# Another order of weight pieces and helpers' work in the step list of an eight-core encoder layer

## Chip, cores and metric

The kernel runs on the 8 cores of one Trainium2 chip; each core runs the same program on its own frames. The metric is the device time of one execution in microseconds, set by the slowest core. Each core has a TensorE (PE in the profile, its weight loads PEld), a VectorE (DVE), a ScalarE (ACT), a GpSimd (POOL) and a SyncE (SP), which here issues all the DMAs.

## The reference

One layer of a hybrid encoder, for 512 frames of a new stream and 64 frames of a running one (1024 cached rows). D is 2048, 8 heads of 128, all in float32:

```
mod = silu(c) @ w_ada + b_ada                  # shift, scale, gate: 3 x 2048
h = rmsnorm(x, norm_g) * (1 + scale) + shift
q, k, v, f, ga, gl, gg, gb, ma, mb = split(h @ w_in)
attn = forgetting_attention(rmsnorm(q), rmsnorm(k), v, log_sigmoid(f + b_f), caches)
y_a = attn * silu(ga)
y_b = silu(layernorm(depthwise31(gl * sigmoid(gg)))) * silu(gb)
out = (sigmoid(ma) * (y_a @ w_oa) + sigmoid(mb) * (y_b @ w_ob)) @ w_out
y = x + gate * out                             # also returned: k, v, log f, last conv rows
```

## The kernel before, in words

Seven cores take 74 frames of the new stream each, with a window of 512 frames that they need as keys; the eighth takes the 64 new frames of the running stream. All weights pass through each core once, 190.62 MB in pieces of mostly 512 KB ([128, 1024] float32), in the order of a list of 338 steps, `STREAM`, that `make_plan` writes. For float32 accuracy each weight and each activation is split in a high and a low part, and three matmuls make one product.

The kinds of pieces: "ada" (modulation, used raw by TensorE), "kv0" (first heads' keys and values), "kv" (one head's keys or values: 24 matmuls of 128 x 512 against all 512 frames), "chunk" (a column piece of q, ga, gl, gg, gb, ma or mb: 512 columns, 2 of 16 row tiles; 8 pieces make a chunk; six matmuls against the core's own frames), "gate" (a row piece of the output gate's weights, no TensorE work: VectorE multiplies it by silu(c) and adds it up, L950), and "pa", "pb", "out" (the output projections, six matmuls a piece). Steps 0 to 79 are the modulation with the first heads' keys and values; the change begins after them. Heads are counted from 0 here.

A piece goes through four engines. SP loads it into one of `RING` = 12 slots once the piece twelve steps before it has been used (L577). ScalarE copies the high part into one of `PARTS` = 8 other slots (L724). VectorE subtracts it, which leaves the low part (L937). TensorE multiplies: L1474 for kv pieces, L1493 for chunks, L1510 for pa and pb, L1524 for out. `AHEAD` says which pieces ScalarE and VectorE prepare in which step.

Beside the pieces there is helpers' work, and the plan gives each of its stages a step on each engine: the engine does the piece of the step (TensorE) or first the stages and then the copies and subtractions (the others). The distances come from `begins(us, n)` and `follows(us, n)`, which count the matmul time of the steps between. Per head these stages stand in a chain: squares of the keys (ScalarE L854; VectorE's low part, L1126), their sum (TensorE L1386), root (ScalarE L860), normed keys (VectorE L1133), joined with former keys from the cache (VectorE L1139), scores (TensorE L1404 to L1407), their maximum (VectorE L1143), exponentials (ScalarE L870), turned probabilities (TensorE L1414), turned values (TensorE L1353, VectorE L1152), values times probabilities (TensorE L1426), attended rows times the gate (VectorE L1167). The former keys of the next head are loaded (L597) once the scores have read the tile. SP does its stages when it has loaded the piece twelve steps on.

GpSimd does the depthwise convolution (31 taps, L694 and L700) in two halves, each begun when the u chunk of its half has been turned and added to the state (L1108). The merge gates (chunks ma, mb) end in sigmoids on ScalarE; the output projections wait for them with the counter `m_ready`. PSUM banks of chunks alternate between two up to the last key/value piece (`TWO_BANKS`) and go round three after it.

The lines of the order before:

```
    for own, (h, v), n in ((("ga", 0), (3, 1), 4), (("gl", 0), (4, 0), 4), (("gg", 0), (4, 1), 4),
                           (("q", 1), (5, 0), 4), (("ga", 1), (5, 1), 4), (("gl", 1), (6, 0), 4),
                           (("gg", 1), (6, 1), 4), (("gb", 0), (7, 0), 4), (("gb", 1), (7, 1), 0)):
        stream += mixed(key_value(h, v), chunk(*own), n)
```

Each line mixes a chunk's 8 pieces with the 2 pieces of a head's keys (v = 0) or values (v = 1) and n gate pieces.

Of the kernel before, what the change touches and what calls it, by code (L numbers as in the profile page):

```python
# [33 lines left out]
KT = D // P  # L34
H = 8
# [34 lines left out]
HC = CW // P  # L70
PIECES = KT // CK
# [24 lines left out]
def make_plan():  # L96
# [33 lines left out]
    for own, (h, v), n in ((("ga", 0), (3, 1), 4), (("gl", 0), (4, 0), 4), (("gg", 0), (4, 1), 4),  # L130
                           (("q", 1), (5, 0), 4), (("ga", 1), (5, 1), 4), (("gl", 1), (6, 0), 4),
                           (("gg", 1), (6, 1), 4), (("gb", 0), (7, 0), 4), (("gb", 1), (7, 1), 0)):
        stream += mixed(key_value(h, v), chunk(*own), n)
    stream += [u for c in range(KT // HC) for name in ("ma", "mb") for u in chunk(name, c)]
# [54 lines left out]
    for name, c in [u[1:3] for u in stream if u[0] == "chunk" and u[3] == 0]:  # L189
        n = where["chunk", name, c, PIECES - 1]  # L190
        if name == "q":
            at("act", n + 1, "q_square", c)
            n = begins(1, n)
            at("dve", n, "q_sums", c)
            n = begins(1, n)
            at("act", n, "q_root", c)
            at("dve", n, "q_norm", c)
            n = follows(10, n)
            pe(n, 0.3, "turn", "q", c)
            at("act", n + 1, "q_cols", c)  # L200
            queries[c] = follows(2.5, n + 1)
# [4 lines left out]
        if name == "gg":  # L206
# [5 lines left out]
            at("act", n + 2, "conv_tail", c)  # L212
# [9 lines left out]
        if name in ("ma", "mb"):  # L222
            at("act", n + 1, "merge_gate", name, c)
# [13 lines left out]
    for t in range(H):  # L237
# [10 lines left out]
        squares = n + 1  # L248
        keep(t + HEADS0, 0, n)
        n = begins(0.5, n)  # L250
# [3 lines left out]
        b = max(follows(6 if t else 3, n), queries[t // HC], bias, follows(2, d + 1))  # L254
        pe(b, 2.3, "scores", t)
        at("sp", b + 1, "past_k", t + 1)
        at("dve", b + 1, "score_max", t)
        e = begins(2, b)
# [9 lines left out]
        pe(n, 0.6, "turn_probs", t)  # L268
        at("act", n + 1, "turned_probs", t)
# [6 lines left out]

    n = max(follows(3, d + 1), where["chunk", "ma", 0, 0])
    pe(n, 0.5, "turn_attended")
    at("act", n + 1, "attended_high")
    at("dve", begins(1, n), "attended_low")  # L280
    n = where["chunk", "ma", 2, 1]
# [77 lines left out]
def build(nc, a, o):  # L359
    ctx = ExitStack()  # L360
    with ctx:
# [875 lines left out]
        def _(pe):  # L1237
# [219 lines left out]
            def piece(n):  # L1457
# [37 lines left out]
                if kind in ("pa", "pb"):  # L1495
# [3 lines left out]
                    if r == 0:  # L1499
                        if j == 0:  # L1500
                            pe.wait_ge(m_ready, 2 * KT // HC - 2 + b)
                            pe.wait_ge(yb_lo_ready if b else ya_lo_ready, 1)
                        if j == 1:
                            pe.wait_ge(m_ready, 2 * KT // HC)
# [150 lines left out]
```

## Time and profile before

| | |
|---|---|
| median of 3 runs | 633.09 us (632.55 to 633.29) |
| time of the profiled execution | 636.94 us |
| its span, slowest core (6) | 635.2 us |
| spans of the other cores | 628.3 to 633.1 us |
| TensorE busy | 590.5 us |
| VectorE busy | 469.9 us |
| ScalarE busy | 368.0 us |
| GpSimd busy | 184.2 us |
| mean DMA rate | 303 GB/s |

The span runs from the first to the last instruction of one core; the execution's own time is 1.7 us longer. The profiled execution is 3.85 us over the median of the runs. Matmuls are pipelined, so their times overlap: the distance from one start to the next is what a matmul costs. In the views, "A <- B" names what ended an idle time of A, and the chain of waits is followed back from the last instruction.

### The profile page before, as it was taken

What the parts mean: (1) busy time and instruction counts of PE and PEld (TensorE: products, weight loads), DVE (VectorE), ACT (ScalarE), POOL (GpSimd) and SP (SyncE); (2) the same over time, 40 slices, a digit from 0 to 9 for tenths busy, and PEclk for the clock granted to TensorE, in tenths of its full rate; (3) what the DMA queues carried; (4) which work ended last, traced back from release to release, by engine and by line L of the source; (5) the groups of instructions that cost most, each with busy time, mean ns of one, the idle gap of its engine ahead of it and who ended that gap; (6) DMA issues with size and microseconds to landing.
All of it is one profiled execution on the core that took longest, in us unless ns stands there. A gap on an engine that the chain in (4) does not pass through costs nothing.

```text
span 635.2 us, 8514 instructions; the slowest of 8 cores (628.3 to 635.2 us)
## 1 busy us (share of the span) xinstructions
PE 590.5 (93%) x3142; PEld 398.2 (63%) x3142; DVE 469.9 (74%) x496; ACT 368.0 (58%) x467; POOL 184.2 (29%) x147
## 2 busy tenths in 40 slices
PE   5359999999999999989999999999999989899986
PEld 4135666667576777757777777776566656556553
DVE  2523333337688867779799986997999978989884
ACT  4423333337657646563754574864966996676762
POOL 2000000000000000089999806999970001100000
PEclk9679999999999999989999999999999989899999
DMA  8999999999999999998999999979999999999993
GB/s 216 316 335 317 328 334 322 329 332 326 322 309 304 227 336 300 308 276 269 281 300 304 322 292 275 333 256 240 327 318 327 338 317 326 309 332 325 338 334 125
DMA packets 56937, 192.53 MB, mean 303 GB/s; under 512 B 9966, under 2 KB 10350, under 8 KB 56383
## 3 DMA queue, kind: packets, MB, share of 16 engines
q1 hardware_dynamic: 56896, 191.99, 95.2%
q8 instruction: 25, 0.41, 0.3%
q14 instruction: 16, 0.13, 0.1%
HBM read 190.62 MB, written 1.34 MB: 302 GB/s over the span
## 4 chain that ended last, share of the span: by engine, by line
PE 58%; DMA 27%; DVE 5%; SPq 4%; ACT 3%; issue 2%; ACTq 0%; DVEq 0%
PE ps L1493 23%; DMA w_raw<-in_w 22%; PE ps L1474 13%; PE ps L1300 5%; DMA past_k<-in_past_k 5%; PE ps L1510 5%; DVE w_lo L937 4%; PE ps L1426 3%; PE ps L1407 2%; PE ps L1524 2%; SPq L628 2%; ACT w_hi L724 2%; PE ps L1271 1%; SPq L577 1%; ACT L715 1%
## 5 line engine op out<-in xcount | busy, mean ns | idle before, releaser
L937 DVE TENSOR_TENSOR w_lo<-w_raw,w_hi 128x1024 fp32r<-128x1024 f32 (+1 forms) x240 | 317.7, 1355 | 73.3 <-ACT w_hi L724 71.8
L724 ACT ACTIVATE w_hi<-w_raw 128x1024 fp32r<-128x1024 f32 (+1 forms) x240 | 245.6, 1048 | 139.3 <-DMA w_raw<-in_w 92.4
L694 POOL TENSOR_TENSOR taps<-ext,conv_w 128x296 f32<-128x296 f32 x62 | 78.4, 1267 | 292.9 <-DVE ext L1108 288.4
L1493 PE MATMUL ps<-w_hi,h_hi 128*74 128x512 f32 (+1 forms) x288 | 117.1, 406 | 3.1 <-DVE w_lo L937 3.0
L1493 PE MATMUL ps<-w_lo,h_hi 128*74 128x512 f32 (+1 forms) x288 | 114.1, 396 | 0.0
L1493 PE MATMUL ps<-w_hi,h_lo 128*74 128x512 f32 (+1 forms) x288 | 113.9, 395 | 0.0
L700 POOL TENSOR_TENSOR acc<-taps,acc 128x296 f32<-128x296 f32 x58 | 94.1, 1623 | 0.0
L1493 PEld LDWEIGHTS ps<-w_hi,h_hi 128*74 128x74 f32 (+1 forms) x288 | 43.3, 150 | 28.5 <-DVE w_lo L937 7.7
L1493 PEld LDWEIGHTS ps<-w_lo,h_hi 128*74 128x74 f32 (+1 forms) x288 | 43.3, 150 | 24.1 <-issue 1.1
L1474 PE MATMUL ps<-h_hi,w_hi 128*128 128x512 f32 x144 | 56.7, 394 | 0.0
L1493 PEld LDWEIGHTS ps<-w_hi,h_lo 128*74 128x74 f32 (+1 forms) x288 | 43.5, 151 | 20.4 <-issue 0.7
L1474 PE MATMUL ps<-h_hi,w_lo 128*128 128x512 f32 x144 | 56.2, 390 | 0.0
L1474 PE MATMUL ps<-h_lo,w_hi 128*128 128x512 f32 x144 | 56.1, 390 | 0.0
L1300 PE MATMUL ps<-h_hi,w_hi 128*128 128x512 f32 x112 | 46.0, 411 | 0.0
L950 DVE SCALAR_TENSOR_TENSOR gate_acc<-w_raw,c_silu,gate_acc 128x1024 f32<-128x1024 f32 x30 | 44.6, 1488 | 0.0
L1271 PE MATMUL ps<-w_raw,c_pad 128*32 128x256 f32 x512 | 36.1, 406 | 8.7 <-DMA w_raw<-in_w 8.6
L1300 PE MATMUL ps<-h_hi,w_lo 128*128 128x512 f32 x112 | 43.9, 392 | 0.0
L1300 PE MATMUL ps<-h_lo,w_hi 128*128 128x512 f32 x112 | 43.8, 391 | 0.0
L979 DVE TENSOR_TENSOR h_lo<-x_t,h_hi 128x512 fp32r<-128x512 f32 x16 | 11.0, 689 | 35.1 <-PE ps L1310 32.7
L762 ACT ACTIVATE x_t<-x_t,shift_s,scale_c 128x448 f32<-128x448 f32 x16 | 12.1, 755 | 39.5 <-DVE scale_c L1001 39.5
L1271 PEld LDWEIGHTS ps<-w_raw,c_pad 128*32 128x32 f32 x512 | 15.1, 116 | 28.8 <-DMA w_raw<-in_w 16.5
L1474 PEld LDWEIGHTS ps<-h_hi,w_hi 128*128 128x128 f32 x144 | 27.1, 188 | 5.8
(196 smaller groups left out, 745.3 us busy)
## 6 DMA issues: line engine op xcount, KB each, us to landing
w_raw<-in_w SPq DMA_DIRECT2D x322, 512.0 KB, 10.2
w_raw<-in_w_kv SPq DMA_DIRECT2D x16, 448.0 KB, 12.3
past_v<-in_past_v SPq DMA_DIRECT2D x8, 576.0 KB, 7.3
x_t<-in_x SPq DMA_DIRECT2D x4, 1024.0 KB, 12.4
past_k<-in_past_k SPq DMA_DIRECT2D x8, 512.0 KB, 10.2
x_own<-in_x_own SPq DMA_DIRECT2D x4, 128.0 KB
out_y<-y_out SPq DMA_DIRECT2D x4, 128.0 KB
ext<-in_state SPq DMA_DIRECT2D x1, 416.0 KB, 10.9
```

Source lines behind the costliest of these rows:

```text
L628: sp.dma_start(dst[:], a[name]).then_inc(const_in, 16)
L694: pool.tensor_tensor(taps[:, w % 2], ext[:, four, w:w + OWN], conv_w[:, four, w:w + 1].broadcast_to([P, HC, OWN]), ALU.mult).then_inc(conv ...
L700: pool.tensor_tensor(acc[:] if w < W else cv[:, four], taps[:, (w - 1) % 2], acc[:] if w > 1 else conv_w[:, four, W:W + 1].broadcast_to([P ...
L724: act.activation(w_hi[:, s % PARTS, 0:w], w_raw[:, n % RING, 0:w], ACT.Copy).then_inc(hi_ready, 1)
L937: dve.tensor_tensor(w_lo[:, n % RING, 0:w], w_raw[:, n % RING, 0:w], w_hi[:, s % PARTS, 0:w].bitcast(F32), ALU.subtract).then_inc(lo_ready, 1)
L950: ins = dve.scalar_tensor_tensor(out=dst, in0=w_raw[:, n % RING], scalar=c_silu[:, k:k + 1], in1=dst, op0=ALU.mult, op1=ALU.add)
L1271: mm = pe.matmul(ps[TC * j:TC * (j + 1), B_SS, 0:2 * P], c_pad[:, CK * q + kk], w_raw[:, n % RING, 2 * P * j:2 * P * (j + 1)], start=(q == ...
L1300: mm = pe.matmul(ps[:, j], w[:, P * j:P * (j + 1)], x[:, k], start=(k == 0 and m == 0), stop=(k == KT - 1 and m == 2))
L1426: mm = pe.matmul(ps[0:OWN, B_AV, 0:P], p_t[0:n, j], v_tok[:, j] if j < ST else past_v[0:n, j - ST], start=(j == 0), stop=(j == KEY_T - 1))
L1474: mm = pe.matmul(ps[:, B_KV], w[:, P * kk:P * (kk + 1)], x[:, k], start=(k == 0 and m == 0), stop=(k == KT - 1 and m == 2))
L1493: mm = pe.matmul(ps[0:WIN - first, chunk_bank(name, c)], x[:, k, first:WIN], w[:, CW * kk:CW * (kk + 1)], start=(k == 0 and m == 0), stop= ...
L1510: mm = pe.matmul(ps[0:OWN, 2 * (j % 2) + b], x[:, k], w[:, CW * kk:CW * (kk + 1)], start=(k == 0 and m == 0), stop=(k == H - 1 and m == 2))
```

## The change

The list of steps keeps its length, 338, and its pieces; their order changes from step 90 on. The keys of head 6 move from the second gl chunk into the second gg chunk, its values into the first gb chunk, head 7's keys into the second gb chunk, and head 7's values are mixed into the first ma and mb chunks. The second gl chunk has no key/value piece. The 32 gate pieces, four in each of eight chunks before, now lie in nine chunks: three in each of the first three and in the last, four in each of the other five. The steps of the second gl chunk are 155 to 165; before, the same chunk had steps 158 to 169, with head 6's keys to 171.

The rules for helpers change with it. Scores of a head wait (in the plan) for the turned probabilities of the head before, and not for its values. The joining of former keys is at least seven steps after the step that frees and loads them. Maximum, exponentials, squares, roots, tails and the turned attention get one to three steps more. The merge gates of the second pair of chunks and later come after the last head's values. The first steps of pa and pb wait for the gates of the chunks that used their banks before, worked out from the list, in place of two fixed numbers.

In the resulting plan the scores of heads 0 to 7 stand at steps 103, 118, 130, 145, 159, 173, 200 and 223 (before: 101, 117, 131, 145, 159, 173, 187, 215), the values of head 7 at step 237 (before: 229). The u chunk of the second half is turned at step 184 (before: 189).

```diff
--- before.py
+++ after.py
@@ -127,11 +127,12 @@
 
     stream += chunk("q", 0)
     later_keys = HEADS0 + 1
-    for own, (h, v), n in ((("ga", 0), (3, 1), 4), (("gl", 0), (4, 0), 4), (("gg", 0), (4, 1), 4),
-                           (("q", 1), (5, 0), 4), (("ga", 1), (5, 1), 4), (("gl", 1), (6, 0), 4),
-                           (("gg", 1), (6, 1), 4), (("gb", 0), (7, 0), 4), (("gb", 1), (7, 1), 0)):
-        stream += mixed(key_value(h, v), chunk(*own), n)
-    stream += [u for c in range(KT // HC) for name in ("ma", "mb") for u in chunk(name, c)]
+    for own, keys, n in ((("ga", 0), (3, 1), 3), (("gl", 0), (4, 0), 3), (("gg", 0), (4, 1), 3),
+                         (("q", 1), (5, 0), 4), (("ga", 1), (5, 1), 4), (("gl", 1), None, 4),
+                         (("gg", 1), (6, 0), 4), (("gb", 0), (6, 1), 4), (("gb", 1), (7, 0), 3)):
+        stream += mixed(keys and key_value(*keys), chunk(*own), n)
+    stream += mixed(key_value(H - 1, 1), chunk("ma", 0) + chunk("mb", 0), 0)
+    stream += [u for c in range(1, KT // HC) for name in ("ma", "mb") for u in chunk(name, c)]
     stream += [(name, j, r) for j in range(KT // HC) for name in ("pa", "pb") for r in range(H // CK)]
     last = HC // CK
     stream += [("out", j, q) for j in range(2) for q in range(PIECES - last)]
@@ -192,10 +193,11 @@
             at("act", n + 1, "q_square", c)
             n = begins(1, n)
             at("dve", n, "q_sums", c)
+            n = begins(3, n)
+            at("act", n, "q_root", c)
             n = begins(1, n)
-            at("act", n, "q_root", c)
             at("dve", n, "q_norm", c)
-            n = follows(10, n)
+            n = follows(8, n)
             pe(n, 0.3, "turn", "q", c)
             at("act", n + 1, "q_cols", c)
             queries[c] = follows(2.5, n + 1)
@@ -209,7 +211,7 @@
             n = follows(8.5, n + 1)
             pe(n, 0.3, "turn", "u", c)
             at("dve", n + 1, "conv_in", c)
-            at("act", n + 2, "conv_tail", c)
+            at("act", n + 5, "conv_tail", c)
             if c:
                 at("sp", n + 3, "store_conv", c)
         if name == "gb":
@@ -219,8 +221,6 @@
             n = follows(4, n)
             pe(n, 0.3, "turn", "gb", c)
             at("act", n + 1, "gate_cols", c)
-        if name in ("ma", "mb"):
-            at("act", n + 1, "merge_gate", name, c)
 
     start, squares, b, d = first + 1, first + 1, bias, first
     kept = {}
@@ -245,17 +245,17 @@
         at("act", n + 1, "k_root", t)
         n = max(begins(3, n), start)
         at("dve", n, "k_norm", t)
-        squares = n + 1
+        squares = n + 3
         keep(t + HEADS0, 0, n)
-        n = begins(0.5, n)
+        n = max(begins(0.5, n), start + 7 if t else 0)
         at("dve", n, "k_join", t)
         at("sp", n + 2, "store_k", t)
         at("sp", max(kept.get((t, 1), first), n), "store_v", t)
-        b = max(follows(6 if t else 3, n), queries[t // HC], bias, follows(2, d + 1))
+        b = max(follows(6 if t else 3, n), queries[t // HC], bias, follows(4, p + 1) if t else 0)
         pe(b, 2.3, "scores", t)
         at("sp", b + 1, "past_k", t + 1)
-        at("dve", b + 1, "score_max", t)
-        e = begins(2, b)
+        at("dve", b + 2, "score_max", t)
+        e = begins(3, b)
         at("act", e, "exp", t)
         n = max(begins(0, b) if t else first + 12, kept.get((t, 1), first), begins(5, d))
         for m in chunk_turns:
@@ -266,6 +266,7 @@
         keep(t + HEADS0, 1, n + 1)
         n = max(follows(6, e), n + 1)
         pe(n, 0.6, "turn_probs", t)
+        p = n
         at("act", n + 1, "turned_probs", t)
         at("dve", n + 1, "probs_inverse", t)
         d = max(follows(8, n + 1), gated[t // HC])
@@ -274,11 +275,13 @@
         at("dve", d + 1, "attend", t)
         start = b + 1
 
+    for name, c in [u[1:3] for u in stream if u[0] == "chunk" and u[3] == 0 and u[1] in ("ma", "mb")]:
+        at("act", max(where["chunk", name, c, PIECES - 1] + 1, d + 2 if c else 0), "merge_gate", name, c)
     n = max(follows(3, d + 1), where["chunk", "ma", 0, 0])
     pe(n, 0.5, "turn_attended")
-    at("act", n + 1, "attended_high")
-    at("dve", begins(1, n), "attended_low")
-    n = where["chunk", "ma", 2, 1]
+    at("act", n + 3, "attended_high")
+    at("dve", begins(1, n + 2), "attended_low")
+    n = max(where["chunk", "ma", 2, 1], follows(3, d + 1))
     at("dve", n, "channel_tiles", 0)
     n = follows(4, n)
     pe(n, 0.2, "channel_sum", 0)
@@ -1497,11 +1500,10 @@
                     j, r = arg
                     b = kind == "pb"
                     if r == 0:
+                        if j < 2:
+                            pe.wait_ge(m_ready, max([i - GATED + 1 for i, c in enumerate(CHUNKS) if i >= GATED and chunk_bank(*c) == 2 * j + b], default=1))
                         if j == 0:
-                            pe.wait_ge(m_ready, 2 * KT // HC - 2 + b)
                             pe.wait_ge(yb_lo_ready if b else ya_lo_ready, 1)
-                        if j == 1:
-                            pe.wait_ge(m_ready, 2 * KT // HC)
                         if j >= 2:
                             pe.wait_ge(m_evac, 2 * (j - 1))
                     for kk in range(CK):
```

## Rows read from the trace of the kernel before

**Rows 1.** The page: busy time, DMA share and rate by slice, GpSimd's multiplications.
```profile
PE 590.5 (93%) x3142; PEld 398.2 (63%) x3142; DVE 469.9 (74%) x496; ACT 368.0 (58%) x467; POOL 184.2 (29%) x147
...
DMA  8999999999999999998999999979999999999993
GB/s 216 316 335 317 328 334 322 329 332 326 322 309 304 227 336 300 308 276 269 281 300 304 322 292 275 333 256 240 327 318 327 338 317 326 309 332 325 338 334 125
...
L694 POOL TENSOR_TENSOR taps<-ext,conv_w 128x296 f32<-128x296 f32 x62 | 78.4, 1267 | 292.9 <-DVE ext L1108 288.4
```

**Rows 2.** Windows of 16 us: PE, PEld, DVE, ACT, POOL, PEclk, DMA share, GB/s.
```profile
272.00:288.00 16.00, 13.64 (x61) 9.45 (x60) 13.10 (x11) 11.18 (x16) 15.53 (x14) 0.89 0.94 277
...
320.00:336.00 16.00, 16.00 (x76) 11.62 (x76) 15.96 (x15) 7.66 (x9) 15.61 (x11) 1.00 0.94 299
...
416.00:432.00 16.00, 16.00 (x72) 11.19 (x71) 14.26 (x10) 10.89 (x12) 15.53 (x13) 1.00 0.64 212
...
448.00:464.00 16.00, 15.46 (x78) 9.16 (x77) 16.00 (x11) 13.74 (x17) 15.69 (x10) 1.00 1.00 343
```

**Rows 3.** Who waited for whom: us in total, times, longest.
```profile
DVE kn L1139 <- DMA past_k<-in_past_k: 11.9, 4, 3.7
...
PE ps L1386 <- DVE sq_lo L1126: 3.9, 3, 2.4
...
PE ps L1493 <- DVE w_lo L937: 3.0, 4, 2.5
```

**Rows 4.** Timeline of TensorE, 277 to 282 us: start, duration, instruction, idle before.
```profile
277.28 0.50 PE L1386 MATMUL ps<-sq_hi,ones_r 128*128 128x512 f32 x1 [2.36 <-DVE sq_lo L1126]
...
277.90 0.63 PE L1493 MATMUL ps<-w_hi,h_hi 128*74 128x512 f32 x1
...
281.26 0.39 PE L1493 MATMUL ps<-w_lo,h_hi 128*74 128x512 f32 x1
```

**Rows 5.** Timeline of VectorE, three stretches.
```profile
274.90 1.11 DVE L1139 TENSOR_TENSOR kn<-kn,past_k 128x448 f32<-128x448 f32 x1 [3.74 <-DMA past_k<-in_past_k]
...
317.69 5.25 DVE L937 TENSOR_TENSOR w_lo<-w_raw,w_hi 128x1024 fp32r<-128x1024 f32 x3
...
445.92 8.12 DVE L937 TENSOR_TENSOR w_lo<-w_raw,w_hi 128x1024 fp32r<-128x1024 f32 x5 [2.77 <-ACT w_hi L724]
```

**Rows 6.** VectorE at 320 to 352 us: weight subtractions (L937), then gate sums (L950).
```profile
320.00:352.00 32.00, 19.30 (x12) 1.00 0.97 301
...
320.00:352.00 32.00, 8.20 (x5) 1.00 0.97 301
```

**Rows 7.** The chain that ended last: start, us, what.
```profile
167.93 1.23 DVE w_lo L937
...
318.33 2.11 PE ps L1426 x18
...
324.02 1.84 PE ps L1407 x6
325.86 2.82 PE ps L1493 x12
...
329.11 5.47 PE ps L1474 x24
...
605.15 14.50 DMA w_raw<-in_w
```

**Rows 8.** Spans and granted clocks of two cores.
```profile
core 6: 635.2 us, clock 0.979
core 7: 628.3 us, clock 0.984
```

**Rows 9.** DMA issues: KB, us to landing; whole run, then 464 to 469, 480 to 484.
```profile
past_k<-in_past_k SPq DMA_DIRECT2D x8, 512.0 KB, 10.2
...
w_raw<-in_w SPq DMA_DIRECT2D x3, 512.0 KB, 5.1
...
w_raw<-in_w SPq DMA_DIRECT2D x3, 512.0 KB, 8.0
```

## The prediction

> **What bounds the kernel now.** I read the page first, then the 16 us windows, then what TensorE waited for, then the chain that ended last. The page [rows 1] shows three near-full resources: TensorE 93% busy, the DMA engines close to 9 tenths in nearly every slice, VectorE 74%. None of them is full throughout, so the stretches decide. Up to about 160 us the weights of the modulation stream in and TensorE waits for them; the change leaves that alone. From 162 us the step list rules. In the windows [rows 2] TensorE is at 16.00 of 16 us in nearly all of that stretch up to 500 us, while the DMA loses time there: 64% with 212 GB/s in 416 to 432, against 343 GB/s when it runs freely. A piece is loaded into a slot once TensorE has done with the piece twelve before it, so a slow TensorE empties the DMA queue. From about 470 us it is the other way: column pieces of 0.524 MB take TensorE 1.41 us each [rows 7], the DMA at the 327 GB/s of the last eight full slices [rows 1] 1.60, and the chain [rows 7] has a transfer of 14.5 us in it at the end, with TensorE behind it. The loads issued at 464 to 469 us still landed after 5.1 us, those at 480 to 484 after 8.0 [rows 9]: the queue was nearly dry near 467 us and has grown since. So the end is set by when the DMA last ran dry, plus a constant, and what TensorE gains before that point comes off the end.
>
> Inside the TensorE-bound part the waits are small [rows 3]: 3.9 us for the low part of a squared key, 3.0 for a low weight part. The first is mostly one wait before 277.28 us: 2.36 us. After it eight matmuls take 3.36 us (277.90 to 281.26), where eight of a column piece take 1.88 (12 in 2.82), another 1.5 us; the granted clock of that window is 0.89, between its two levels of 1.2 and 2.4 GHz [rows 2, 4, 7]. Its cause stands on VectorE: the joining of former keys waited 3.74 us for their transfer, and the low square stood behind it [rows 5]. Such waits for former keys come to 11.9 us in 4 places [rows 3]. The second is VectorE's pace: at 320 to 352 us it was busy without a break, 19.30 us of it weight subtractions and 8.20 gate sums [rows 2, 6]; from 446 us five subtractions take 8.12 us, 1.6 to 1.7 each [rows 5], where one alone takes 1.23 [rows 7]. GpSimd's convolution ran 15.6 of each 16 us in both windows.
>
> **The change part by part.** No work is added or removed: every piece, matmul, transfer and store is there before and after. Only places move.
>
> *Clearing the key path.* The joining of keys now stands seven steps after the load of the next former keys, which the scores release. Seven steps are about 14 us (a head's scores come every 14 steps, 28 to 29 us), and the transfer takes 10.2 us [rows 9], so VectorE should find it landed. The cover is that distance; where the DMA is 4 us slower than its median, the wait is back. Worth on the slowest core: 2.4 + 1.5 = 3.9 us. Bound below: 0, if it does not fall on the slowest core; core 7 took 628.3 us where this one took 635.2 [rows 8]; I take 3.9 for the profiled execution and 2 for the median of runs, whose slowest core must have been about 3.9 us faster than this one.
>
> *Key/value pieces later.* A key/value piece costs TensorE 5.47 us, a column piece 1.41 (24 matmuls, and 12 in 2.82) [rows 7], and both cost the DMA the same. Of the eight pieces of heads 6 and 7 (counted from 0) six move one chunk of eight column pieces on, the last two among the two chunks after. The pieces of head 7's values (10.9 us of TensorE) now lie among the first two merge-gate chunks, and scores, turned probabilities and values of head 7 go one chunk later. Two effects there. First, from 445.9 us on TensorE walked behind subtractions of 1.7 us [rows 5]; eight such pieces times 0.3 us is 2.4, less a turn of about half a microsecond that filled some of it: 2 us. Key/value pieces among them now give VectorE time to get ahead, so the 2 us go; bounds 0 and 2.5. Second, the dry point moves on, from the loads of 464 to 469 us to those issued at the end of the second pair of merge-gate chunks, 480 to 484 us before. All of TensorE's work up to there is the same as before, so with no other gain they are issued at the same time; but the queue ahead of them is short now, and they land 5.1 us after their issue and not 8.0 [rows 9]: 2.9 us gained, and all loads behind them follow at the DMA's own rate. Bounds 0 (TensorE's pace up to there, with key/value pieces and head 7's work between, still leaves the queue as long) and 4.
>
> *Gate pieces over nine chunks, and the gap that this opens.* The second GLU chunk (steps 155 to 172 with half of the next) now holds 12 column pieces, 6 gate pieces and no key/value piece. TensorE needs 12 x 1.41, scores 2.5 (1.84 for the products with the keys), values 2.11 and small turns 1.1 [rows 7]: 22.6 us. VectorE has 18 steps at 1.68 (19.30 + 8.20 us for 11.4 and 5 of them, one cut off by the window's edge) = 30.2, and 4.5 of a head's small operations (32.0 - 27.5) [rows 6]: 34.7 us. Before, a chunk had 14 steps with two key/value pieces among them, and the two engines balanced: 14 x 1.68 + 4.5 = 28 us against 8 x 1.41 + 2 x 5.47 + 5.7 = 28. The shortfall is 12 us. It is covered as far as VectorE is ahead when it begins. Before, the third subtraction from 317.69 us on, ended at 322.9, is of the key/value piece that TensorE began at 329.1, after scores and two column pieces [rows 5, 7]: a lead of three pieces. Each piece of lead covers 34.7/12 = 2.9 us. With three the new loss is 12 - 8.7, about 4 us with the wait spread over many pieces; with five or more (eight high-part slots allow seven, and VectorE has fewer gate pieces and no waits for keys before it) it is 0; with a lead of one it is 9. I take 4, range 0 to 9. The DMA has 18 pieces and a head's former keys and values there (512 and 576 KB, two pieces more), 20 x 1.60 = 32 us, less than VectorE's 34.7; it is late next, and adds nothing while VectorE is the slower.
>
> Here a page of the Trainium skill speaks against the change. The trace shows subtractions of 1.6 to 1.7 us beside GpSimd in place of 1.23, half a microsecond of holding up [rows 5, 7]. "SBUF — State Buffer", section "SBUF: two separate sides", says that the pair of ports is an exclusive lock held for the whole instruction. If every one of the 18 steps waited out a whole GpSimd multiplication (1.27 us in the profile [rows 1]) the 34.7 would be 18 x 2.5 + 4.5 = 49.5 us, and the loss 49.5 - 22.6 - 8.7 = 18. By that rule the steps would be longer than the rows have them, so the sum goes by the rows.
>
> *Other moves.* Root and norm of queries, tails, squares, merge gates and the turned attention go one to six steps later; each has slack and issues nothing new. Scores no longer follow the values of the head before: the values' 2.1 us only change places. The stores of k and v and the loads of former keys and values go through SP's queue with their steps, weight loads behind them. A store that waits for its joined keys holds those up; it still stands two steps behind the join, as before. I cost that at 0, bounds -1 and +2. The first output projections wait for the same merge gates under another rule: 0.
>
> Sum for the profiled execution, whose time was 636.94 (span 635.2 and 1.7 around it): -3.9 - 2 - 2.9 + 4 = -4.8, so 632.1. It lies 3.85 above the median of 633.09; there the first term is 2, so -2.9: 630.2 us.
>
> **The rivals.** *A, the forecast*: 630.2, a loss in the gap of 2 to 6 us against 6.9 gained: 628 to 632.
> *B, VectorE is the bound in the second GLU chunk and the lead is one or none*: loss 9 rather than 4, plus up to 2 if waits of over 2 us cost the slow starts seen at 278 us: 633.09 - 6.9 + 9 to 11 = 635 to 637. For it: VectorE is already at 32.0 of 32 us there. Against: its waits for keys just before go away. It decides from a loss of 8.2 us on (6.9 of gain and 1.27, which is 0.2%, about what a measurement of this kernel can tell from no change).
> *C, a draw*: the lead is two and 6 to 7 us are lost, or the dry point gives nothing because head 7's work fills TensorE there: 632.5 to 634. For it: all three resources are near full, and moving work leaves their sums alone.
> *D, the gap costs nothing*: the lead is five. 633.09 - 6.9 = 626. For it: VectorE has three fewer gate pieces up to there (5 us) and 11.9 us of waits less.
> *E, the lock is whole*: 633.09 - 6.9 + 18 = 644; the rows are against it, 0.02. It is the skill's exclusive lock, by the section named above.
>
> **How the numbers follow.** A 0.36, C 0.22, D 0.16, B 0.24, E 0.02. A is faster by over 0.2% for nine tenths, with D 0.32 + 0.16 = 0.48; slower by over 0.2% are B and E, 0.26, less 0.01 of B at its edge, 0.25; the same 0.27. The likeliest is 630.2; the range reaches from D to the upper part of B, 626.0 to 636.5, and leaves out E, the worst of B and a little below D.
>
> **What would show it.** Right: no DMA wait before the joined keys and no wait of over 1 us before L1386 after 240 us; TensorE waits for low weight parts totalling some 4 us between 310 and 345 us, with VectorE at 16 of 16 there; the window with 64% DMA share is gone and no window between 400 and 480 is under 85%; the last long transfer of the chain, which ended at 605.15 + 14.50 = 619.65 us before [rows 7], ends near 615. Wrong: TensorE idle over 7 us in the second GLU chunk (B), or none (D); a new wait for a score's keys, a gate's turn or a value; a last landing that stays although TensorE came earlier, which would mean that the DMA's rate and not its dry time set the end.

## The result, and the profile after

The kernel after took 650.44 us (median of 4), the kernel before 632.82 us on the same chip: ratio 1.0273, 95% interval 1.023 to 1.0316. 630.2 us was forecast; the time lies outside the range. One of the four executions, 663.02 us, ran on two cores at a granted clock of 0.93; the ratio goes by the other three and makes the loss 17.3 us. The text counts heads from 0; the expectation of the kernel with the bare gap and the sums apart, that of the kernel after with the bare gap, and the words "head 8" count from 1.

The page of the kernel after (slowest core, 7; the line of the multiplications has moved from L694 to L697):

```profile
PE 595.3 (92%) x3142; PEld 401.4 (62%) x3142; DVE 470.0 (72%) x496; ACT 369.6 (57%) x469; POOL 174.6 (27%) x147
...
DMA  8999999999999999999599896997889999999993
GB/s 244 321 331 312 339 334 313 338 325 331 302 276 288 287 268 298 278 297 320 178 287 306 262 328 192 286 305 268 293 257 320 330 339 331 331 340 320 347 323 109
...
L697 POOL TENSOR_TENSOR taps<-ext,conv_w 128x296 f32<-128x296 f32 x62 | 76.7, 1238 | 299.1 <-DVE ext L1111 294.5
```

The work is what it was, VectorE's to 0.1 us [rows 1], but the DMA now has several thin slices in the middle where it had one. Its windows on core 7 (PE, PEld, DVE, ACT, POOL, PEclk, DMA share, GB/s) say where:

```profile
304.00:320.00 16.00, 9.24 (x50) 7.33 (x48) 15.76 (x15) 9.32 (x13) 15.61 (x12) 0.87 0.86 264
320.00:336.00 16.00, 16.00 (x74) 11.28 (x73) 11.31 (x10) 8.86 (x12) 15.45 (x16) 0.92 0.68 192
...
352.00:368.00 16.00, 10.84 (x49) 7.17 (x50) 13.51 (x16) 9.38 (x12) 0.00 (x0) 0.79 0.86 247
...
384.00:400.00 16.00, 13.01 (x60) 9.09 (x59) 12.63 (x11) 10.16 (x12) 14.41 (x12) 0.89 0.61 196
...
448.00:464.00 16.00, 16.00 (x72) 10.70 (x71) 14.07 (x10) 10.92 (x12) 15.61 (x12) 1.00 0.74 241
464.00:480.00 16.00, 16.00 (x80) 11.31 (x79) 11.33 (x11) 9.77 (x12) 5.20 (x4) 1.00 0.73 251
```

In three windows TensorE loses 3.0 to 6.8 of 16 us. The same windows of the kernel before (core 6, its slowest):

```profile
304.00:320.00 16.00, 15.77 (x85) 11.73 (x84) 13.00 (x11) 11.60 (x16) 15.53 (x13) 1.00 0.96 300
...
352.00:368.00 16.00, 16.00 (x78) 11.86 (x77) 15.64 (x18) 8.39 (x13) 11.73 (x7) 1.00 0.99 322
...
384.00:400.00 16.00, 16.00 (x81) 12.06 (x79) 11.93 (x11) 9.44 (x13) 13.08 (x12) 1.00 1.00 296
```

What TensorE waited for on core 7 of the kernel after (us in total, times, longest):

```profile
PE ps L1361 <- DVE v_tok L1155: 6.8, 1, 6.8
...
PE ps L1407 <- ACT p_t L883: 6.2, 1, 6.2
...
PE ps L1389 <- DVE y_a L1170: 4.2, 2, 3.0
...
PE ps L1496 <- DVE w_lo L940: 2.6, 2, 1.8
```

None of the first three was there before, on any core; they are waits for a helper's result, not for weights. The first, in the timelines of TensorE and of VectorE (start, duration, instruction, idle before):

```profile
305.53 0.60 PE L1356 MATMUL ps<-ident,kv_raw 128*128 128x128 f32 x4
...
311.21 0.39 PE L1477 MATMUL ps<-h_hi,w_lo 128*128 128x512 f32 x1
318.36 0.76 PE L1361 MATMUL ps<-ident,nat 74*128 74x74 f32 x4 [6.76 <-DVE v_tok L1155]
```

```profile
308.60 3.47 DVE L940 TENSOR_TENSOR w_lo<-w_raw,w_hi 128x1024 fp32r<-128x1024 f32 x2
311.99 1.31 DVE L1129 TENSOR_TENSOR sq_lo<-sq,sq_hi 128x512 fp32r<-128x512 f32 x1
313.23 1.10 DVE L1142 TENSOR_TENSOR kn<-kn,past_k 128x448 f32<-128x448 f32 x1
314.25 1.82 DVE L940 TENSOR_TENSOR w_lo<-w_raw,w_hi 128x1024 fp32r<-128x1024 f32 x1
316.00 1.70 DVE L953 SCALAR_TENSOR_TENSOR gate_acc<-w_raw,c_silu,gate_acc 128x1024 f32<-128x1024 f32 x1
317.63 0.68 DVE L1155 TENSOR_TENSOR v_tok<-ps,past_v 128x512 f32<-128x512 f32 x1
```

The values of head 3 were turned at 305.53 (step 153). The queries' turn of step 154 writes the same PSUM bank, so it has to wait until VectorE has read it; that read came twelve microseconds later, in its turn in VectorE's queue. Before, the two turns stood at steps 148 and 152. The second wait, in ScalarE's timeline:

```profile
344.14 1.06 ACT L727 ACTIVATE w_hi<-w_raw 128x1024 fp32r<-128x1024 f32 x1 [1.30 <-DMA w_raw<-in_w]
345.39 1.06 ACT L727 ACTIVATE w_hi<-w_raw 128x1024 fp32r<-128x1024 f32 x1 [0.18 <-DMA w_raw<-in_w]
347.98 1.06 ACT L727 ACTIVATE w_hi<-w_raw 128x1024 fp32r<-128x1024 f32 x1 [1.53 <-DMA w_raw<-in_w]
351.88 1.06 ACT L727 ACTIVATE w_hi<-w_raw 128x1024 fp32r<-128x1024 f32 x1 [2.84 <-DMA w_raw<-in_w]
355.24 1.06 ACT L727 ACTIVATE w_hi<-w_raw 128x1024 fp32r<-128x1024 f32 x1 [2.31 <-DMA w_raw<-in_w]
356.21 0.52 ACT L881 ACTIVATE p_t<-ps 128x444 f32<-128x444 f32 x1
356.63 0.29 ACT L882 ACTIVATE p_t<-ps 128x148 f32<-128x148 f32 x1
356.80 0.22 ACT L883 ACTIVATE p_t<-ps 64x74 f32<-64x74 f32 x1
```

Scores of head 5 (step 173) stand one step behind the turned probabilities of head 4 (step 172) and write the banks in which these lie. TensorE had turned them at 344.70 us. Their copy, three instructions of 0.8 us together, began at 356.21 us, behind the copies of weight pieces, the last three of which waited for pieces that had not landed. The third: the key sums of heads 6 and 7 stand in the very step of the values of heads 5 and 6 (188 and 214), in the same bank. Such a wait also holds up the loads, since a slot comes free when TensorE has used its piece: the DMA share of 0.68 at 320 to 336 us follows the first wait.

### The profile page after: what moved, and what is told of

It is laid out like the page before. It is cut to its first block, busy times and chain, and to the rows that moved or that the text cites. A ratio compares the mean times of both kernels' runs of the same rounds, so it can differ in the third digit from the quotient of the medians.

```text
span 649.7 us, 8516 instructions; the slowest of 8 cores (639.1 to 649.7 us)
## 1 busy us (share of the span) xinstructions
PE 595.3 (92%) x3142; PEld 401.4 (62%) x3142; DVE 470.0 (72%) x496; ACT 369.6 (57%) x469; POOL 174.6 (27%) x147
## 4 chain that ended last, share of the span: by engine, by line
PE 53%; DMA 21%; DVE 13%; issue 5%; SPq 4%; ACT 3%; DVEq 0%; ACTq 0%
DMA w_raw<-in_w 21%; PE ps L1496 20%; PE ps L1477 9%; PE ps L1303 7%; DVE w_lo L940 6%; PE ps L1512 4%; PE ps L1274 3%; DVE gate_acc L953 3%; ACT w_hi L727 2%; PE ps L1526 2%; SPq L631 2%; PE ps L1410 2%; SPq L580 1%; PE ps L1429 1%; DVE stat_max L1146 1%
## 5 line engine op out<-in xcount | busy, mean ns | idle before, releaser
L940 DVE TENSOR_TENSOR w_lo<-w_raw,w_hi 128x1024 fp32r<-128x1024 f32 (+1 forms) x240 | 311.1, 1329 | 93.3 <-ACT w_hi L727 92.5
L697 POOL TENSOR_TENSOR taps<-ext,conv_w 128x296 f32<-128x296 f32 x62 | 76.7, 1238 | 299.1 <-DVE ext L1111 294.5
L703 POOL TENSOR_TENSOR acc<-taps,acc 128x296 f32<-128x296 f32 x58 | 84.3, 1453 | 0.0
L953 DVE SCALAR_TENSOR_TENSOR gate_acc<-w_raw,c_silu,gate_acc 128x1024 f32<-128x1024 f32 x30 | 47.0, 1566 | 0.0
L1274 PE MATMUL ps<-w_raw,c_pad 128*32 128x256 f32 x512 | 37.8, 426 | 6.5 <-DMA w_raw<-in_w 6.5
```

The source lines that it names most:

```text
L697: pool.tensor_tensor(taps[:, w % 2], ext[:, four, w:w + OWN], conv_w[:, four, w:w + 1].broadcast_to([P, HC, OWN]), ALU.mult).then_inc(conv ...
L703: pool.tensor_tensor(acc[:] if w < W else cv[:, four], taps[:, (w - 1) % 2], acc[:] if w > 1 else conv_w[:, four, W:W + 1].broadcast_to([P ...
L940: dve.tensor_tensor(w_lo[:, n % RING, 0:w], w_raw[:, n % RING, 0:w], w_hi[:, s % PARTS, 0:w].bitcast(F32), ALU.subtract).then_inc(lo_ready, 1)
L953: ins = dve.scalar_tensor_tensor(out=dst, in0=w_raw[:, n % RING], scalar=c_silu[:, k:k + 1], in1=dst, op0=ALU.mult, op1=ALU.add)
L1274: mm = pe.matmul(ps[TC * j:TC * (j + 1), B_SS, 0:2 * P], c_pad[:, CK * q + kk], w_raw[:, n % RING, 2 * P * j:2 * P * (j + 1)], start=(q == ...
```

## The experiments

Theory 1, "placing": what costs are these close pairs. Theory 2, "gap": the second gl chunk (term d of the prediction). Ratios are to the kernel before on the same chip, with 95% intervals.

**Order and rules, one without the other.** Two kernels: the piece order of after with the helper rules of before, and the reverse. (The first keeps the places of after for merge gates and attended rows.)

> The new order of pieces with the helpers' rules of before: the turn of queries 1 stands four steps behind the turn of values 3 and no score stands behind its neighbour's turned probabilities; the key sums of heads 6 and 7 still stand in the step of values 5 and 6. Theory 1 (the loss is a few TensorE waits made by stages set too close): the waits of 6.8 and 6.2 us go, the one of 4.2 us stays, time 634 to 638. Theory 2 (the loss is VectorE's and the DMA's shortage in the second gl chunk, whatever the helpers do): time 645 or more, TensorE still short there.

> The order of pieces of before with the new helpers' rules: turns of values 3 and queries 1 stand in steps 156 and 157, the key sums of heads 6 and 7 in the steps of values 4 and 6. Theory 1: the same kinds of waits appear, 5 us before the turn and 3 and 3 us before the sums, time 640 to 646. Theory 2: no loss, 629 to 633.

Order only 1.0171 [1.0142, 1.0199]; rules only 1.0168 [1.0121, 1.0214]. Either half alone costs over half of the loss, and the two do not add up. With the order alone TensorE waits for low weight parts (6.8 us in 4 on the slowest core), and ahead of key sums for the values' read (4.1) and for the squares (3.8); one of the former is in neither main kernel, as the key sum of head 3 fell into the step of values 1. With the rules alone it waits ahead of the turn (5.4) and of key sums (2.7 in 2 for the values' read, 2.5 for squares; on core 4, 0.7 us shorter, 4.3 in 2).

**One pair apart.** The values' turn goes two steps behind the queries'; in the other kernel the key sum two steps behind the values.

```diff
+            if n <= m <= n + 2:
+                n = m + 2
...
+        if t and d <= n <= d + 1:
+            n = d + 2
```

> The changed kernel with the turn of values 3 two steps behind the turn of queries 1 in place of one before it; all that hangs on it moves with it, so scores 5 stand five steps behind turned probabilities 4. Theory 1: both waits of 6.8 and 6.2 us and their slow starts go, the key sums' waits stay, time 636 to 640. Theory 2: VectorE's shortage shows up as waits of the same total elsewhere, 646 to 650.

> The changed kernel with the key sums of heads 6 and 7 two steps behind values 5 and 6 in place of in the same step. Theory 1: only the 4.2 us of waits before the sums and some 1.7 us of slow starts go, time 643 to 646. Theory 2: no change, 648 to 651.

Turn apart (the scores of head 5 move off their pair with it) 1.0114 [1.0088, 1.0141]; sums apart 1.0247 [1.0215, 1.0278]. Without the turn's wait the scores' wait is gone too, and more than half of the loss with them; the rest then shows as waits for low weight parts (5.3 us in 2) and one of 3.1 us that comes back below. With the sums apart their wait falls from 4.2 to 0.6 us, but the time hardly moves (1.0273 to 1.0247, inside the intervals): theory 1 had that gain wrong.

**Parts of the order and of the rules.**

```diff
...
-                         (("q", 1), (5, 0), 4), (("ga", 1), (5, 1), 4), (("gl", 1), None, 4),
...
+                         (("q", 1), (5, 0), 4),
+                         (("ga", 1), (5, 1), 4),
+                         (("gl", 1), None, 0),
...
```

(Order only, with the gate pieces so; the chunks not shown have four each, so the half of the second gg chunk that belongs to the gap keeps two, against the expectation's "nothing else". Join only: the kernel before with the line below; merge gates and attended rows keep their places of after.)

```diff
-        n = begins(0.5, n)
+        n = max(begins(0.5, n), start + 7 if t else 0)
         at("dve", n, "k_join", t)
```

> The new order of pieces with the helpers' rules of before (as the run 'order only', ratio 1.017), but the gate pieces at 4 a chunk over eight chunks with none in the second gl chunk: that stretch then has 12 column pieces and nothing else. Theory 'shortage' (the gap left by moving key/value pieces, filled with gate pieces, is where TensorE starves of subtracted weights; term d): the waits for w_lo between 320 and 375 us fall from 8 to 11 us over the cores to under 3, and the ratio to 1.003 to 1.010. Rival 'placing' (the loss of the order is in key sums and turns that landed beside unfinished work): those waits (key sums 4.1 us, squares 3.8) stay, the ratio stays at 1.014 to 1.018.

> The kernel before with one part of the change alone: the join of the former keys at least seven steps after their load was asked for (with the merge gates and attended values as in the kernel after). Theory 'term a is real': VectorE's wait for past_k and the key sum's wait behind it (2.36 us and about 1.5 us of slow starts) go, and the time falls by 2 to 4 us, ratio 0.994 to 0.998. Rival 'given back later' (the DMA is dry 30 us on, at 448 to 464 us, so that TensorE waits there for whatever was gained): ratio 0.999 to 1.001 with the windows 448:480 longer in waits by as much as was gained.

No gates in gap 1.0141 [1.0095, 1.0187]: the waits between 300 and 350 us are gone, those of key sums for the values' read are 5.1 us in 2, and the time falls by only 0.003 from order only, inside the intervals. So theory 2 alone falls. Join only 1.0006 [0.998, 1.0031]: VectorE's waits for former keys are gone, the key sum's wait of 2.4 us too, the time stands.

**Everything apart.**

Both edits above in one kernel, with the scores two steps further back; once on the order of after, once on that of before.

```diff
-        b = max(follows(6 if t else 3, n), queries[t // HC], bias, follows(4, p + 1) if t else 0)
+        b = max(follows(6 if t else 3, n), queries[t // HC], bias, follows(4, p + 3) if t else 0)
```

> The kernel after with all three close pairs set apart (turn of queries before the turn of values, scores three steps behind the turned probabilities' copy, key sums two steps behind the values). Theory 'both causes add' (placing 1.6%, shortage 1.1 to 1.7%): no wait of a helper over 1.5 us before 400 us, but the waits for w_lo of the run 'turn apart' stay (3.0, 3.25, 1.0, 1.1 us), ratio 1.007 to 1.012. Rival 'placing alone': the ratio falls to 0.996 to 1.002, the predicted gain appearing. Rival 'the rest shows up elsewhere': ratio 1.014 to 1.020.

> The kernel with the old order of pieces and the new rules of the helpers (as 'rules only', ratio 1.017), with the three close pairs set apart as in 'all apart'. Theory 'both causes add': without the new order there is no shortage in the second gl chunk, so that what is left is the cleared key path: ratio 0.993 to 1.001. Rival 'the rules cost by themselves' (score path later, so that the last values end later and the merge chunks wait): ratio 1.008 to 1.017 with the waits after 400 us.

All apart 1.0165 [1.0122, 1.0208]; rules apart 1.0113 [1.0052, 1.0173]. Both are over what I expected, and all apart is not better than the turn apart alone (1.0114, on another chip). In all apart the first gb chunk waits 3.4 us at 361 us for VectorE's u product, which reads the bank that it writes; the product stands two steps ahead of the chunk, as in the kernel before, where nothing waits for it. In rules apart a key sum waits 2.6 us for its squares and a turn 2.0 us for values on the slowest core. So I suspected one common cause: VectorE's backlog, which any pair would meet.

**VectorE unburdened.** GpSimd's taps 2 to 30 on one column only, in the kernels after and before (most of the convolution left out).

```diff
+    wide = OWN if w < 2 else 1
-    pool.tensor_tensor(taps[:, w % 2], ext[:, four, w:w + OWN], ...
+    pool.tensor_tensor(taps[:, w % 2, :, 0:wide], ext[:, four, w:w + wide], ...
...
```

> The kernel after, with GpSimd's convolution done whole only for its first two taps and its last sum, and on one column for the other taps: most of the convolution is left out, so that GpSimd is all but idle. Its VectorE neighbours then take 1.2 to 1.3 us instead of 1.6 to 1.7 us, and VectorE is no longer at 16 of 16 us in 304 to 368 us. Theory 'one cause: whatever TensorE waits for stands in VectorE's backlog': the waits for the turned values (5.4 to 6.8 us), for w_lo and for y_a fall below 1 us each, and the ratio comes to within 0.005 of that of the run 'before light conv'. Rival 'the places themselves cost': the waits stay at 4 us and more, and the ratio stays 0.015 and more above that of 'before light conv'.

> The kernel before with the same cut in GpSimd's convolution (most of the convolution is left out): the control of 'after light conv'. In the kernel before TensorE is already busy 16 of 16 us in 304 to 432 us, so that a faster VectorE can give back only the key sum's wait (2.4 us), and that for past_k is a DMA's: ratio 0.990 to 1.000. Rival 'VectorE bounds the kernel before too' (rival B of the prediction): ratio under 0.985.

After 1.0225 [1.0169, 1.0281], before 0.9962 [0.9947, 0.9977]: the 2.6% between them stay, and that theory falls. The turn's wait is halved (6.8 to 3.5 us), the scores' wait longer (6.2 to 8.3). VectorE's timeline in the light kernel after (core 0), then what ScalarE waited for on that core at 290 to 370 us, and TensorE in the whole run:

```profile
306.20 0.62 DVE L1144 TENSOR_TENSOR kn<-kn,past_k 128x448 f32<-128x448 f32 x1
311.25 1.22 DVE L942 TENSOR_TENSOR w_lo<-w_raw,w_hi 128x1024 fp32r<-128x1024 f32 x1 [4.43 <-ACT w_hi L729]
312.39 1.28 DVE L955 SCALAR_TENSOR_TENSOR gate_acc<-w_raw,c_silu,gate_acc 128x1024 f32<-128x1024 f32 x1
313.59 0.68 DVE L1157 TENSOR_TENSOR v_tok<-ps,past_v 128x512 f32<-128x512 f32 x1
```

```profile
ACT w_hi L729 <- DMA w_raw<-in_w: 34.1, 17, 4.2
```

```profile
PE ps L1409 <- ACT p_t L885: 8.3, 1, 8.3
...
PE ps L1363 <- DVE v_tok L1157: 3.5, 1, 3.5
```

VectorE idles 4.43 us ahead of the read of the turned values, because in between stands the subtraction of a piece for whose copy ScalarE waited 4.25 us, until it had landed. A helper's stage stands behind weight pieces of later steps: it is late by VectorE's backlog or by the DMA's, whichever is longer, and one can be cleared without gain.

**Both, with the sums and with the light convolution.**

> As 'no gates in gap' (ratio 1.014), with the key sums of heads 7 and 8 two steps behind the values in place of in the same step: the waits for y_a (3.4 and 1.7 us there) should go. Theory 'close pairs cost their wait and nothing hides it' (the path through TensorE is serial): ratio 1.003 to 1.008. Rival 'the order itself, one to two chunks later for heads 6 to 8, costs by its place': ratio 1.011 to 1.016, with other waits in the stead of these.

> As 'all apart' (ratio 1.0165), with the convolution cut as in 'after light conv' (most of it is left out): every close pair set apart and VectorE unburdened at once. In the stretch of steps 155 to 172 (18 pieces of 0.52 MB, 9.4 MB; at the 336 GB/s of the fullest windows 28 us of DMA for some 22.6 us of TensorE) the DMA then is the only thing slower than TensorE. Theory 'both VectorE and the DMA are short there': weights still come late, TensorE's waits between 300 and 370 us stay at 3 to 6 us, now behind the landing of pieces, and the ratio lies 0.003 to 0.010 above that of 'before light conv' (0.996), 0.999 to 1.006. Rival 'VectorE alone was short': ratio 0.994 to 0.998. Rival 'something else': over 1.010.

Old rules, bare gap, sums apart: 1.003 [1.0015, 1.0046], as theory 1 wanted; the key sums' 5.1 us of waits were worth 1.1% here, where the same edit in the kernel after gave 0.3% at most. All apart with light convolution: 1.0086 [1.0056, 1.0116], higher than expected. Its windows (core 1), with VectorE free and the convolution nearly gone:

```profile
304.00:320.00 16.00, 15.34 (x79) 11.49 (x78) 14.03 (x17) 11.38 (x14) 0.00 (x0) 1.00 1.00 339
320.00:336.00 16.00, 16.00 (x79) 11.29 (x78) 10.69 (x12) 8.34 (x12) 0.00 (x0) 1.00 1.01 286
336.00:352.00 16.00, 15.19 (x74) 11.49 (x73) 13.50 (x16) 7.56 (x9) 0.00 (x0) 1.00 1.01 342
352.00:368.00 16.00, 12.11 (x55) 8.46 (x54) 11.93 (x13) 10.06 (x13) 0.00 (x0) 0.89 0.99 281
```

The DMA is full in all four: this stretch has 9.4 MB of weights for 22.6 us of TensorE, 28 us at 339 GB/s. A full DMA is not yet a late one, though: in the kernel before with the light convolution its share is 0.97 to 1.00 from 304 to 352 us too, and TensorE is at 16.00 in each window. That the DMA makes the gap's cost is so argued from this sum and from ScalarE's waits, and not shown by itself. The largest wait left is one of 3.9 us, ended at 361.8 us, for the u product behind a sigmoid that stood behind copies of late pieces.

**The predicted gain.** Only the values of head 7 moved into the first ma and mb chunks, order and gate pieces of before otherwise, with the join's rule and without it; merge gates and attended rows again keep their places of after.

```diff
-                            (("gg", 1), (6, 1), 4), (("gb", 0), (7, 0), 4), (("gb", 1), (7, 1), 0)):
+                            (("gg", 1), (6, 1), 4), (("gb", 0), (7, 0), 4), (("gb", 1), None, 0)):
...
+    stream += mixed(key_value(H - 1, 1), chunk("ma", 0) + chunk("mb", 0), 0)
...
```

> The run 'late values of head 8' again for its ratio (two undisturbed times, 630.6 and 631.5 us, beside 635.2 of the kernel before). Theory 'the fuller DMA ahead of the merge pays' (term of the dry point): ratio 0.991 to 0.997. Rival 'nothing, those two times were luck': ratio 0.998 to 1.002.

> As 'late values again' but with the former keys' join where it stood before: tells apart how much is the join and how much the last values' place. The key sum's wait of 2.4 us is then there again on the cores that had it (two of eight in the profile of before). Theory 'the place of the last values pays by itself': ratio within 0.002 of that of 'late values again'. Rival 'only both together': ratio 0.998 to 1.001 where the run with both is under 0.996.

With the join 0.9949 [0.9929, 0.9968], 628.97 us beside 632.12, faster than both kernels of this study; without it 0.9958 [0.9945, 0.9971]. (A first run of the former, as "late values of head 8", has only two usable times, 630.60 and 631.54 us beside 635.23, and no ratio.) Windows of the former (core 7):

```profile
416.00:432.00 16.00, 15.72 (x72) 10.33 (x71) 15.29 (x13) 11.38 (x14) 15.61 (x12) 1.00 0.96 330
...
448.00:464.00 16.00, 16.00 (x88) 10.83 (x87) 15.43 (x12) 10.84 (x15) 15.61 (x11) 1.00 0.93 281
```

The window with a DMA share of 0.64 has 0.96, and at 448 us TensorE is full again, with 88 matmuls in place of 78 [rows 2]. The gates over nine chunks, with the same places of merge gates and attended rows:

> The kernel before with the gate pieces alone changed: 3 each in the first three chunks and in the last, 4 in the five between. VectorE's work of four gate pieces moves by some 30 to 150 us, into a chunk (second gb) where it is busy 10 to 14 of 16 us. Theory 'VectorE's backlog decides': the first half gets lighter by three pieces (4 to 5 us of VectorE) ahead of the saturated stretch 304 to 368 us, nothing there changes, ratio 0.997 to 1.003. Rival 'every move of the plan costs by chance, as it shifts which helper stands in the backlog': a new wait of over 2 us on several cores, ratio 1.006 and more.

1.0021 [1.0001, 1.004]: a new wait of 2.6 us for the values' read, as the key sum of head 3 fell into the step of values 1 (126).

**The account.** The kernel after without the four gate pieces of the second gl chunk, and that with all pairs apart.

> The kernel after with one edit: its gate pieces 4 a chunk over eight chunks, none in the second gl chunk (12 column pieces there, 6.3 MB in place of 9.4). The close pairs stay (turn of values 4 and of queries 2 one step apart, scores 6 one step behind the turned probabilities, key sums 7 and 8 in the same step as the values). Theory 'the gap drains the lead of the weight pieces, and the close pairs then wait for what stands behind late pieces': the first two waits (6.8 and 6.2 us) fall to under half, the key sums' stay, ratio 1.010 to 1.018. Rival 'the pairs cost alike without the gap': ratio 1.020 to 1.027.

> The kernel after with both mended: no gate pieces in the second gl chunk, and the three kinds of close pairs set apart. If the two causes are the whole account, it comes to the height of 'gap bare, sums apart' (1.003) or, with the join's and the helpers' new places, of the late values' gain: ratio 0.996 to 1.004. Rival 'a third cause': over 1.007.

| | six gate pieces in the gap | two |
|---|---|---|
| pairs close | 1.0273 (after) | 1.0182 [1.014, 1.0224] |
| pairs apart | 1.0165 | 1.0077 [1.0044, 1.0109] |

Rows differ by 0.0108 and 0.0105, columns by 0.0091 and 0.0088, each to about 0.006: within that the two edits add. In other kernels the same edits were worth other amounts (the turn alone 0.0159 of after, the sums alone 0.0026; the gate pieces 0.003 under the old rules), so the table prices these two edits and not each pair. What TensorE waited for with the bare gap and close pairs (core 7):

```profile
PE ps L1367 <- DVE v_tok L1161: 7.8, 1, 7.8
...
PE ps L1395 <- DVE y_a L1176: 4.6, 2, 3.4
...
PE ps L1413 <- ACT p_t L889: 0.8, 1, 0.8
```

The scores' wait (6.2 us) needed the gap, as expected; the turn's, at the gap's beginning, did not fall, against the expectation. 1.0077 is over what two causes alone should leave. TensorE with the bare gap and all apart (core 5):

```profile
317.28 0.66 PE L1366 MATMUL ps<-ident,kv_raw 128*128 128x128 f32 x4 [1.26 <-ACTq L820]
320.90 0.80 PE L1399 MATMUL ps<-sq_hi,ones_r 128*128 128x512 f32 x1 [2.96 <-DVE sq_lo L1139]
321.50 0.63 PE L1400 MATMUL ps<-sq_lo,ones_r 128*128 128x512 f32 x1
321.92 0.63 PE L1506 MATMUL ps<-w_hi,h_hi 128*104 128x512 f32 x1
322.35 0.63 PE L1506 MATMUL ps<-w_hi,h_lo 128*104 128x512 f32 x1
```

The turn of values 3 waits 1.3 us for ScalarE's read of the turned queries, two steps ahead of it, and the key sum of head 5 waits 3 us for VectorE's low squares. Their stage stands three steps ahead of the sum, as in the kernel before (no bank is shared here), but VectorE comes to it at 319.56 us, behind three subtractions of 5.09 us. Beside the late values with the join (0.9949) the kernel with both edits is 1.3%, 8.1 us, too slow; 4.2 of them are these two waits, some 1.5 the slow starts behind them (0.43 us apart, where 0.23 is usual), and 2.4 stay open. A key sum near 170 us waits 2.4 us for its squares on this core, but 1.1 or less on six others, and 0.5 to 1.8 in the kernel before.

## Why the prediction was wrong

- *"Other moves ... each has slack ... I cost that at 0, bounds -1 and +2."* This step failed. The new rules alone, with the old order, cost 0.0168, 10.6 us on the scale of this kernel, where I had 0; in the kernel after three waits for a helper's result come to 17.2 us on the slowest core. Setting all pairs apart gives back 0.0108, 6.8 us, the turn alone 0.0159; the difference between these two is not explained. I had counted what the moved stages issue, and not who shares a PSUM bank with them: turn and turn, sum and values, scores and turned probabilities. "A new wait for a score's keys, a gate's turn or a value" was listed as a sign of error and priced nowhere.
- *Gap, loss 4, range 0 to 9.* Four of the six gate pieces cost 0.009, 5.7 us (0.003 under the old rules): the size lies in the range. The form was another: I wanted some 4 us of waits for low weight parts between 310 and 345 us, and the slowest core has one of 0.8. "It is late next, and adds nothing while VectorE is the slower", said of the DMA, did not hold: with VectorE unburdened ScalarE waited for landings (34.1 us in 17), and the helpers' stages stood behind these late pieces.
- *Clearing the key path, 3.9 profiled and 2 of the median.* VectorE's waits for former keys went in every kernel that had the rule. Alone that gave nothing (ratio 1.0006, [0.998, 1.0031]), and between the two kernels with late values 0.0009 (0.6 us), inside their intervals: mis-sized. In the run without the join the slowest core had the wait of 2.4 us; why it was worth only 0.6 was not tested.
- *Key/value pieces later, 2.9 and 2.* The move of head 7's values brought 2.7 us (0.0042) alone, and the sum of both terms was too large by 2.2. The first effect fits (88 matmuls in place of 78 from 448 us). The second came another way than I said: the dry window filled, but the loads issued at 480 to 484 us took 8.9 us to land in the kernel with late values (8.0 before, 5.1 forecast), those at 464 to 469 us 7.0 (5.1 before) [rows 9]. How the 2.7 us divide is not shown. In the kernel after nothing of it is to be seen: windows at 0.74 and 0.73 of DMA share stand at 448 to 480 us, where I wanted none under 0.85; TensorE came there after 16 us of new waits.
- *The last long transfer near 615.* It began at 619.51 and took 14.57 us, so that it ended at 634.1 and not near 615 (before at 619.65 [rows 7]); the time was lost ahead of it.
- *Rival E, the exclusive lock, 644 us.* The time is nearer to it than to any other, by chance: with the convolution cut, subtractions in 304 to 368 us took a mean of 1.22 us in place of 1.49 to 1.68, and the loss stayed. "SBUF — State Buffer", section "SBUF: two separate sides", of the Trainium skill has the lock held for a whole instruction; these runs show some 0.4 us of holding up for each subtraction, not a GpSimd instruction of 1.27. The kernel before (core 6), and with the light convolution (core 3), mean in ns:

```profile
L937 DVE TENSOR_TENSOR w_lo<-w_raw,w_hi 128x1024 fp32r<-128x1024 f32 x23 | 36.1, 1597 | 0.3 <-ACT w_hi L724 0.3
```

```profile
L939 DVE TENSOR_TENSOR w_lo<-w_raw,w_hi 128x1024 fp32r<-128x1024 f32 x25 | 30.0, 1217 | 9.5 <-ACT w_hi L726 9.5
```

Sum by the runs, of the kernel after: -0.6 - 2.7 + 5.7 (gate pieces) + 6.8 (pairs) + 5.7 (the two waits in the last kernel and their slow starts) = +14.9 of the 17.3 us measured. It takes the two gains to be in the kernel after unseen, and the last 5.7 us are waits of the kernel with both edits: in the kernel after other waits stand in their place, so that the 6.8 is what the edit gave back net of them. The other 2.4 stay open; no run moves the pieces of head 6 alone. With the old rules, the bare gap and the sums apart the new order stands at 1.003, against 0.9958 with the late values alone.

## What to carry to other kernels

Before moving a stage in an in-order plan, list each resource that it takes from another stage (a PSUM bank, a buffer) and the time at which that one's last reader comes, in its queue's order and not in microseconds of work: here a copy of 0.8 us kept TensorE waiting for 6.2 us. Price the distance by the later of the engine's backlog and the landing of the piece that it stands behind. Then take the moves singly: here one of them gave 0.4%, and the others together cost some seven times as much.

## What the runs showed of the hardware

- A wait of TensorE empties the DMA queue for a while: after 6.76 us the DMA moved 192 GB/s in the next window, with the bare gap after 7.8 us 140 GB/s. The weight piece behind which the turned probabilities stood was issued at 342.59 us and took 12.6 us to land, but that this comes from the first wait is not shown: with the bare gap the first wait was longer and the scores' wait only 0.8 us.
- After waits of 3 us and more TensorE's matmuls start 0.43 us apart in place of 0.23: from 320.5 to 322.3 us after 6.76 us of waiting, from 394.3 to 397.6 after 2.99. The granted clock of the latter window is 0.89, between the two levels of 1.2 and 2.4 GHz. The eight slow starts there cost 1.5 us, half as much again as the wait.
- VectorE's subtraction of two SBUF operands takes a mean of 1.22 us with GpSimd's convolution cut and 1.60 beside it, yet taking that load off gave the kernel before only 0.4%.
